# A routed transformer on one core: latent attention reordered with split query weights, the last gates split by position, expert gates turned later, turned rotary keys in a bank of their own

## The edit

- Latent layer: the query weights come as four chunks of 512 columns in place of two of 1024, and are split; the queries' products are `product3` over the split latents, and the unsplit sum `cqT` is gone. GpSimd subtracts the lower parts of `qi_1`, `uk`, `uv` and `uq_0` to `uq_2`, VectorE that of `uq_3`, behind the selection. Seven turned blocks use four banks, with the rotated keys in a bank of their own; each pair of key heads comes ahead of its two index heads; the attention's scores wait for each head's rotated query by itself.
- Gates of the last layer: the weights come as four half chunks, are split, and the residual rows are split as they are turned; the products are `product3`. VectorE and ScalarE split the chunks between the two tiles of positions.
- Gates of the first layer: the splits of `cin0_0` and `cin1` stand ahead of the turned second tile on VectorE; on ScalarE `cin1` stands behind the first sigmoid.
- First expert: the gates are turned behind the second of four down weights, into banks 0 and 1.

```diff
     out["pT"] = np.ascontiguousarray(a["p_2"][:, 0].transpose(0, 2, 1))
-    for n, kt, width in (("mlp_in", KT, 256), ("mlp_out", 4, 512), ("ple_proj", 2, D), ("ple_gate", KT, 512)):
+    for n, kt, width in (("mlp_in", KT, 256), ("mlp_out", 4, 512), ("ple_proj", 2, D)):
         out["w_" + n] = np.stack([blocks(w, kt, width) for w in a["w_" + n + "_2"]])
+    out["w_ple_gate0"], out["w_ple_gate1"] = (blocks(a["w_ple_gate_2"][l], kt, 512) for l, kt in ((0, KT), (1, 4)))
     ab = a["w_in_ab_2"][0].reshape(D, 6, 512)
...
     odd = np.concatenate([CNOPE + rotated, CNOPE + (rotated ^ 16), plain])
-    out["w_uq"] = blocks(np.stack([uq[:, :, 0][:, :, even], uq[:, :, 1][:, :, odd]], 2).reshape(CQ, -1), 3, D)
+    out["w_uq"] = blocks(np.stack([uq[:, :, 0][:, :, even], uq[:, :, 1][:, :, odd]], 2).reshape(CQ, -1), 3, 512)
     qi = a["w_qi_2"][0].reshape(CQ, IDX_HEADS, 64)
...
                       None if last < 1 else (rows_ready, ROWS[f"dn{l}"] + 3 + h), True)
-            for i in range(2):
-                chunk(f"pg{l}{i}", d["w_ple_gate"][l, 0, i], KT, 512,
-                      (gemm_ready, GROUP[f"ple{l}"] + 3 + i))
+            for h in range(2):
+                for u in range(1 + l):
+                    chunk(f"pg{l}{h}{u}", d[f"w_ple_gate{l}"][u, h], KT // (1 + l), 512,
+                          (gemm_ready, GROUP[f"ple{l}"] + 3 + h) if u == l else None, l == 1)
         for i, n in enumerate(("aq", "ak", "av", "bq", "bk", "bv")):
...
         chunk("uv", d["w_uv"][0, 0], 2, D, (gemm_ready, GROUP["uv"] + 4), True)
-        for i in range(2):
-            chunk(f"uq{i}", d["w_uq"][0, i], 3, D, (gemm_ready, GROUP["uq"] + 8 * i + 8))
+        for i in range(4):
+            chunk(f"uq_{i}", d["w_uq"][0, i], 3, 512, (gemm_ready, GROUP["uq"] + 4 * i + 4), True)
         second_layer_chunks(1, d["w_oc"])
         def slot(name):
...
                 src = turn_bank(end, t, j)[:, :].rearrange("p (k q) -> p k q", k=4)
+                if mul is None and parts:
+                    hi, lo = (x[:, 4 * j:4 * j + 4, t * P:(t + 1) * P] for x in (hn_hi, gate_lo))
+                    link(dve.tensor_copy(hi, src))
+                    dve.tensor_tensor(lo, src, hi, ALU.subtract).then_inc(hn_made, 1)
+                    continue
                 if mul is None:
...
                 norm_dve(dve, end, 1)
+            if before_last is not None:
+                before_last(dve)
             turned_tile(dve, end, 1, mul, parts)
...
         def turned_gates_act(act):
...
                 act.wait_ge(pgt_ready, g + 1)
-                act.copy(PgT.rearrange("p e l -> p (e l)")[:, 512 * g:512 * g + 512], bank[2 + g % 2][:, :]).then_inc(pgt_done, 1)
+                act.copy(PgT.rearrange("p e l -> p (e l)")[:, 512 * g:512 * g + 512], bank[g % 2][:, :]).then_inc(pgt_done, 1)
         def route_pe(pe):
...
                     pe.wait_ge(pgate_done, 2 * e + t + 1)
-                    last = pe.transpose(bank[2 + g % 2][:, i * P:(i + 1) * P], pick_g[:, (2 * e + t) % NE], ident)
+                    last = pe.transpose(bank[g % 2][:, i * P:(i + 1) * P], pick_g[:, (2 * e + t) % NE], ident)
                 last.then_inc(pgt_ready, 1)
         def route_pool(pool):
...
                         pe.wait_ge(gather_read, 2 * KT)
-                        turn_gates(pe)
             pe.wait_ge(hid_done, e + 2)
-            if first:
-                pe.wait_ge(pgt_done, 8)
             for b in range(4):
...
                 last.then_inc(expert_used if n < 3 else down_ready, 1)
+                if first and n == 1:
+                    turn_gates(pe)
             pe.wait_ge(yo_done, e + 2)
+            if first:
+                pe.wait_ge(pgt_done, 8)
             pe.wait_ge(pg_staged, 2 * e + 2)
...
         def expert_act(act, e, e2):
...
             act.activation(sg[:, e2, :], bank[0][:, :], ACT.Silu).then_inc(gate_acted, 1)
+            act.wait_ge(hid_turned, e + 1)
+            act.copy(hidT[:, e2, :], bank[2][:, :]).then_inc(hid_copied, 1)
             if type(e) is int and e == 0:
                 turned_gates_act(act)
-            act.wait_ge(hid_turned, e + 1)
-            act.copy(hidT[:, e2, :], bank[2][:, :]).then_inc(hid_copied, 1)
             act.wait_ge(down_ready, e + 1)
...
                 dve.tensor_scalar(xg[:, e], xgT[:, HALF + e], 1.0, None, ALU.mult).then_inc(xg_staged, 1)
+            dve.wait_ge(gate_acted, e + 2)
+            dve.wait_ge(up_ready, e + 1)
+            dve.tensor_tensor(hid[:, e, :], bank[1][:, :], sg[:, e, :], ALU.mult).then_inc(hid_done, 1)
             dve.wait_ge(pgt_done, 1)
...
                 dve.tensor_scalar(pg[p0:p0 + 64, e, half, :], PgT[p0:p0 + 64, e, :], 1.0, None, ALU.mult).then_inc(pg_staged, 1)
-            dve.wait_ge(gate_acted, e + 2)
-            dve.wait_ge(up_ready, e + 1)
-            dve.tensor_tensor(hid[:, e, :], bank[1][:, :], sg[:, e, :], ALU.mult).then_inc(hid_done, 1)
...
         hid_s = rm.take(HID_BUFS, L)
+        gate_lo = parts_in_work("gate_lo", [P, KT, L], rm.at)
+        assert rm.at + KT * L <= WORK - 2 * L - TT * D - 512
         tmpm = xnm.rearrange("p t (h n) -> p (t h) n", h=2)
...
                 split_upper(act, u)
-            close_act(act, MLP + 3 * l, rows_ready, [ROWS[f"dn{l}"] + j + 1 for j in range(4)], tmpm)
+            for t in range(TT):
+                post_act(act, MLP + 3 * l, rows_ready, [ROWS[f"dn{l}"] + j + 1 for j in range(4)], tmpm, t)
+                if l == 1:
+                    for u in range(2):
+                        split_upper(act, f"pg{l}{t}{u}")
+        def before_gates(dve):
+            split_lower(dve, "cin0_0")
+            split_lower(dve, "cin1")
         def mlp_dve(dve, l):
...
             dve.wait_ge(grow_loaded, 16 * (2 * l + 2))
-            close_dve(dve, MLP + 3 * l, tmpm)
+            if l == 0:
+                close_dve(dve, MLP + 3 * l, tmpm, before_last=before_gates if l == 0 else None)
+                return
+            end = MLP + 3 * l
+            for h in range(2):
+                gained(dve, end, tmpm, 0, h)
+            residual(dve, end, tmpm, 0)
+            turned_tile(dve, end, 0, parts=True)
+            for u in range(2):
+                split_lower(dve, f"pg{l}0{u}")
+            for h in range(2):
+                gained(dve, end, tmpm, 1, h)
+            for u in range(2):
+                split_lower(dve, f"pg{l}1{u}")
+            residual(dve, end, tmpm, 1)
+            turned_tile(dve, end, 1, parts=True)
         def split_early_pool(pool, l):
...
                     n = GROUP[f"ple{l}"] + 2 * t + h
-                    wait_chunk(pe, f"pg{l}{h}")
-                    wg = slot(f"pg{l}{h}")
                     pe.wait_ge(gemm_freed, n - 3)
+                    if l == 0:
+                        wait_chunk(pe, f"pg{l}{h}0")
+                        wg = slot(f"pg{l}{h}0")
                     for k in range(KT):
...
                             wait_turned(pe, end, (2, 2, 3, 4)[2 * t + k // 4])
-                        last = pe.matmul(bank[n % 4][:, :], hn[:, k, t * P:(t + 1) * P], wg[:, k, :], start=k == 0, stop=k == KT - 1)
+                        if l == 0:
+                            last = pe.matmul(bank[n % 4][:, :], hn[:, k, t * P:(t + 1) * P], wg[:, k, :], start=k == 0, stop=k == KT - 1)
+                            continue
+                        if k % 4 == 0:
+                            wg = split_chunk(pe, f"pg{l}{h}{k // 4}")
+                        last = product3(pe, bank[n % 4][:, :], [x[:, k, t * P:(t + 1) * P] for x in (hn_hi, gate_lo)],
+                                        [x[:, k % 4, :] for x in wg], k == 0, k == KT - 1)
+                        if t == 1 and k == 3:
+                            last.then_inc(chunk_used, 1)
                     last.then_inc(gemm_ready, 1)
...
                 split_upper(act, "cin0_0")
-                split_upper(act, "cin1")
             act.wait_ge(gemm_freed, n)
...
                 for h in range(2):
+                    if l == 0 and t == 0 and h == 1:
+                        split_upper(act, "cin1")
                     if l == 0 and t == 1 and h == 1:
...
         def ple_dve(dve, l):
-            if l == 0:
-                split_lower(dve, "cin0_0")
-                split_lower(dve, "cin1")
             link = stepper(dve, dve_step)
...
         cct = r9.take(TT, CW)
-        cqT = r9.take(3, L)
-        latT_hi, latT_lo = (parts_in_work(n, [P, 5, L], r9.at + 5 * L * i) for i, n in enumerate(("latT_hi", "latT_lo")))
-        oTc = work[:, r9.at:r9.at + KT * L].rearrange("p (k l) -> p k l", k=KT)
-        r9.take(2, 5, L)
         krep = r9.take(TT, P)
...
         kiT = r9.take(L)
+        assert r9.at >= AFTER_N + KT * L
+        latT_hi, latT_lo = (parts_in_work(n, [P, 5, L], r9.at + 5 * L * i) for i, n in enumerate(("latT_hi", "latT_lo")))
+        oTc = work[:, r9.at:r9.at + KT * L].rearrange("p (k l) -> p k l", k=KT)
+        r9.take(2, 5, L)
         wi = r9.take(TT, IDX_HEADS)
...
```

(62 more changed lines are left out.)

## What the kernel has to compute

```python
def second_block(x, p, ...):
    h = x
    for i in range(2):
        hn = rms(h, g_mix_pre[i])
        y = mixer_ab(hn, ...) if i % 2 == 0 else mixer_c(hn, pos, ...)
        h = h + rms(y, g_mix_post[i])
        hn = rms(h, g_mlp_pre[i])
        y = jnp.square(jax.nn.relu(hn @ w_mlp_in[i])) @ w_mlp_out[i]
        h = h + rms(y, g_mlp_post[i])
        gate = jax.nn.sigmoid(h @ w_ple_gate[i])
        h = h + gate * (p[i] @ w_ple_proj[i])
    return h

def mixer_c(h, pos, w_in, g_cq, g_ckv, w_uq, w_qi, w_uk, w_uv, w_out):
    cq, ckv, krope, kidx, widx = split_cols(h @ w_in, (384, 256, 32, 64, 8))
    cq, ckv = rms(cq, g_cq), rms(ckv, g_ckv)
    q = (cq @ w_uq).reshape(Bn, S, 16, 64 + 32)
    q_lat = jnp.einsum('bshd,chd->bshc', q[..., :64], w_uk)
    q_full = jnp.concatenate([q_lat, rope(q[..., 64:], pos)], axis=-1)
    k_rope = rope(krope[:, :, None, :], pos)[:, :, 0]
    kv = jnp.concatenate([ckv, k_rope], axis=-1)
    qi = partial_rope((cq @ w_qi).reshape(Bn, S, 8, 64), pos)
    ki = partial_rope(kidx[:, :, None, :], pos)[:, :, 0]
    # per query: score = sum over 8 heads of wi * relu(qi . ki), causal;
    # the 64 best keys are kept; softmax attention of 16 heads over them;
    # o_lat @ w_uv, then @ w_out
```

## Baseline

| | |
|---|---|
| median of three runs | 2330.2 us |
| the profiled execution, its own time | 2326.68 us |
| its span | 2324.9 us, 26591 instructions |
| mean granted TensorE clock | 0.909 of full speed |
| PE (TensorE matmul) busy | 1899.7 us, 82% |
| DVE (VectorE) busy | 876.3 us, 38% |
| ACT (ScalarE) busy | 718.0 us, 31% |
| POOL (GpSimd) busy | 193.3 us, 8% |
| chain that ended last | PE 53%, DMA 36%, DVE 6%, ACT 3% of the span |
| HBM traffic | 616.52 MB read, mean 266 GB/s |

### Profiler output for the unedited kernel

The page is one execution under the profiler, slowest core; times in us unless marked ns, Lnnn a source line. Parts: engine busy times, 40 slices in busy tenths (PEclk is TensorE's granted clock), DMA queues, the critical chain, the costliest instruction groups (busy, mean ns, idle before and its releaser), DMA issues.

```text
span 2324.9 us, 26591 instructions
## 1 busy us (share of the span) xinstructions
PE 1899.7 (82%) x10688; PEld 1176.4 (51%) x10688; DVE 876.3 (38%) x1603; ACT 718.0 (31%) x1250; POOL 193.3 (8%) x195
## 2 busy tenths in 40 slices
PE   6999999999986556565656666667989999889998
PEld 5766787789941111111111111116748885757885
DVE  4354877865640000000000000006547744746743
ACT  4243577665320000000000000004445533455531
POOL 1100121261020000000000000001000000210000
PEclk9999999999988888878787878788989999999999
DMA  8543333445789999999999999993505553504552
GB/s 353 212 142 140 101 120 125 133 124 197 273 364 428 428 428 428 428 428 428 428 428 428 428 428 428 429 428 149 192 19 186 186 181 152 184 30 172 182 198 109
DMA packets 66289, 618.99 MB, mean 266 GB/s; under 512 B 8064, under 2 KB 16768, under 8 KB 21648
## 3 DMA queue, kind: packets, MB, share of 16 engines
q1 hardware_dynamic: 54592, 598.98, 64.2%
q10 hardware_dynamic: 9248, 10.49, 1.8%
q0 software_dynamic: 2352, 8.19, 1.0%
HBM read 616.52 MB, written 1.11 MB: 266 GB/s over the span
## 4 chain that ended last, share of the span: by engine, by line
PE 53%; DMA 36%; DVE 6%; ACT 3%; issue 1%; POOL 0%; SPq 0%; DVEq 0%; ACTq 0%; POOLq 0%
DMA ring<-in_w_edown 17%; DMA ring<-in_w_eup 17%; PE bank L505 9%; PE bank L507 9%; PE bank L506 9%; PE bank L2746 5%; PE bank L2748 3%; PE bank L2583 2%; PE bank L593 2%; PE bank L2608 2%; PE bank L2852 2%; PE bank L1203 1%; PE bank L1779 1%; PE bank L1111 1%; DVE ring_parts L476 1%
## 5 line engine op out<-in xcount | busy, mean ns | idle before, releaser
L470 ACT CAST ring_parts<-ring 128x2048 fp32r<-128x2048 f32 (+3 forms) x143 | 263.1, 1842 | 178.3 <-DMA ring<-in_w_mlp_out 86.7
L476 DVE TENSOR_TENSOR ring_parts<-ring,ring_parts 128x2048 fp32r<-128x2048 f32 (+2 forms) x115 | 257.7, 2246 | 160.1 <-ACT ring_parts L470 155.5
L2656 DVE TENSOR_TENSOR work<-bank,work 128x512 f32<-128x512 f32 x14 | 9.7, 691 | 802.4 <-PE bank L2583 802.4
L2583 PE MATMUL bank<-ring,work 128*32 128x512 f32 x1024 | 169.1, 794 | 135.8 <-DMA ring<-in_w_egate 72.1
L2608 PE MATMUL bank<-ring,work 128*32 128x512 f32 x1024 | 176.4, 826 | 100.8 <-DMA ring<-in_w_edown 93.9
L487 POOL TENSOR_TENSOR ring_parts<-ring,ring_parts 128x512 fp32r<-128x512 f32 x100 | 131.5, 1347 | 1273.5 <-ACT ring_parts L470 1273.5
L2583 PE MATMUL bank<-work 128*32 128x512 f32 x1024 | 149.4, 714 | 70.7 <-DMA work<-in_w_eup 60.9
L505 PE MATMUL bank<-hT_hi,ring_parts 128*128 128x256 f32 (+2 forms) x584 | 196.4, 336 | 0.3 <-issue 0.3
L507 PE MATMUL bank<-hT_hi,ring_parts 128*128 128x256 f32 (+2 forms) x584 | 187.1, 320 | 0.0
L506 PE MATMUL bank<-hT_lo,ring_parts 128*128 128x256 f32 (+2 forms) x584 | 186.9, 320 | 0.0
L2746 PE MATMUL bank<-hn_parts,ring_parts 128*128 128x512 f32 x512 | 178.1, 392 | 0.1
(11 more groups left out here) (402 smaller groups left out, 3361.9 us busy)
## 6 DMA issues: line engine op xcount, KB each, us to landing
ring<-in_w_edown SPq DMA_DIRECT2D x64, 2048.0 KB, 26.3
work<-in_w_eup SPq DMA_DIRECT2D x33, 2048.0 KB, 25.9
ring<-in_w_egate SPq DMA_DIRECT2D x33, 2048.0 KB, 25.9
work<-in_w_egate SPq DMA_DIRECT2D x31, 2048.0 KB, 25.8
ring<-in_w_eup SPq DMA_DIRECT2D x31, 2048.0 KB, 26.1
ring<-in_w_mlp_in SPq DMA_DIRECT2D x32, 1024.0 KB, 4.9
ring<-in_w_mlp_out SPq DMA_DIRECT2D x32, 1024.0 KB, 4.9
ring<-in_w_ada SPq DMA_DIRECT2D x12, 2048.0 KB, 9.3
```

The source lines that it names most:

```text
L470: act.copy(halves_of(name, ring_parts)[1], halves_of(name, ring)[0]).then_inc(hi_made, 1)
L476: dve.tensor_tensor(lo, halves_of(name, ring)[0], hi, ALU.subtract).then_inc(lo_made, 1)
L2583: last = pe.matmul(bank[which][32 * n:32 * n + 32, :], rows[:, 2 * c + k2, :], w[:, k2, 512 * n:512 * n + 512], start=c == 0 and k2 == 0, ...
```

## Timing with the edit

The kernel now needs 0.66% less time.

The changed kernel takes 2315.9 us in the median of six runs (2312.8 to 2319.2), against 2330.6 us for the kernel before (six runs, 2326.8 to 2338.5). The ratio is 0.9934, with a 95% interval of 0.9915 to 0.9952: 14.8 us less, and at least 11 us less by the interval. 2313.5 us had been predicted.

What follows compares the result with a forecast made beforehand. TensorE was taken to pace the kernel where the change acts, except experts bound by weights at 428 GB/s. Experts 4, first gates 4, latent 5, last gates 3.7: 2330.2 - 16.7 = 2313.5 us, between 2304 and 2323 8 times in 10.

Steps and rivals of the forecast that it cites:

- First gates, forecast 4 us: First layer's gates: VectorE's 4.20 us of splits move into its waits for TensorE, the next gate product hides the rest: 4 us.
- Latent layer, forecast 5 us net: Latent layer: cheaper query products, an earlier attention and less VectorE work, minus GpSimd's slowing of VectorE: net 5 us.
- the forecast 3.4 us: Query products: 48 plain ones costing 20.73 us become 144 rounded ones costing 17.3 us, 3.4 us less.
- forecast as 1 us given back: Latent layer: GpSimd has four more chunks to split, which may slow VectorE's index loop: minus 1 us.
- forecast as 1 us won: Latent attention: it no longer waits for the last rotated query, 1 us less.
- the forecast 1.5 us: Latent layer: VectorE loses a sum and a split in front of the index queries, 1.5 us less.
- Experts, forecast 4 us: First expert: later gate turning frees down weights' slots sooner; half of 8.7 us stream idling before the plateau recovered: 4 us.
- Last gates, forecast 3.7 us: Last layer's gates: 96 products take 22.1 us instead of 28.0; after 2.2 us given back, 3.7 us less.
- two stretches of 13.99 us: Last gates: the plain products' time before the change, counted as 28.0 us in all.
- gave back 2.2 us: Last gates: four half chunks must be loaded and split in order, and the second position's residual queues behind: minus 2.2 us.
- the strongest way to a slower kernel in the forecast: Latent layer: late query weight splits lose 15 us, experts' stream gains nothing, ending at 2337 us; slower had chance 0.04.

## Afterwards

### Why the prediction came out right, and where its steps were off

**The main cause.** The kernel became 14.8 us faster (2330.6 to 2315.9 us) by four gains in four stretches, and the larger part is waits taken away, not cheaper products. The largest piece against the kernel before is the first layer's gates: the stretch from their first to their last product fell from 35.3 to 29.9 us, and with this one edit in the kernel before, the whole took 2323.8 us in place of 2329.9 us measured beside it. The latent layer gave 4.7 us (108.6 to 103.9 us), the experts' stream 3.1 us (891.1 to 888.0 us, means of three and five profiles), the last gates 2.6 us (54.5 to 51.9 us, means of three and five). These add to 15.8 us, against 14.8 us of the medians. That they are so near is in part chance: whole executions of one kernel differ by 6 us, and the stretch between the experts and the first gates, whose program is the same, took 361.6 us in the profile of the kernel before and 364.9 us in that of the changed one (364.0 to 365.7 us in all six kernels with at least three of the parts, and 361.6 us in both kernels with none or one of them), in part at a lower clock in the first layer's attention. Whether the change causes this is open.

The forecast of the whole, 16.7 us less, is near because its misses cancel in part: against the stretches the first gates were forecast 1.4 us too small and the other three 0.3, 0.9 and 1.1 us too large.

**First gates, forecast 4 us for taking 4.20 us of VectorE's splits from the chain: right in mechanism, too small, 5.4 us.** The wait for the norm, 3.5 us before, went as forecast. What was missed is the clock: behind that wait TensorE ran in part at the lower clock, with a granted mean of 0.82 from 1957.6 to 1967 us; the turn of blocks took 1.22 us and the product's sixteen instructions 8.44 us. Without the wait the clock stays at 1.00 and they take 0.87 and 6.87 us. With the splits put back into the changed kernel the wait was 3.5 us again and the product took 8.56 us. So of the 5.4 us, 3.5 us are standing and 1.9 us slow running behind the wait (0.35 us in the turn, 1.57 us in the product). The Trainium skill's page "TensorE: Matmul & The Clock Gate" (section "What's actually happening") has the clock set by how busy the engine has been, half rate when it stood idle; by that rule, this trace agrees here: 0.82 behind the wait, 1.00 without. The length of a wait alone does not tell the clock behind it: in the changed kernel's last gates a wait of 1.9 us was followed by 0.58.

**Latent layer, forecast 5 us net: the sum was near (4.7 us), its terms were not.** The products did get cheaper, though by less than the forecast 3.4 us: the query stretch fell from 20.7 to 17.9 us, 2.8 us, because the last of the four weight chunks was split by VectorE only behind the selection and TensorE waited 0.65 us for it. Of that only 1.8 us came through: with plain queries in the new order the layer took 105.7 us against 103.9 us. GpSimd's extra splits held VectorE's index loop (it adds up the index scores of eight heads before the keys are selected), whose steps took up to 1.26 us until 2004 us. This had been forecast as 1 us given back, and it was 1.1 us: the queries start 52.9 us behind the gates in place of 51.8 us with plain queries. The attention's wait for the last rotated query was forecast as 1 us won; it went, but ScalarE's table load of 1.28 us, which had hidden behind it, then stood on the chain, and 0.4 us was left: the queries end 8.7 us earlier than before and the first exponential starts 9.1 us earlier. The order itself carried more than the forecast 1.5 us: the layer in its old form behind the shortened gates took 109.8 us (mean of two kernels) against 105.7 us in the new order with plain queries, 4.1 us, of which 1.3 us is the lower clock under the index queries of the old form in these two; against the kernel before it is 2.9 us. Part of that, too, is the contention: the first eight steps of the index loop took 6.4 us in the kernel before, beside GpSimd's splits, and 4.4 us with plain queries in the new order, where those splits are over by then. The forecast counted GpSimd only as a loss; how much of the order's gain this is, no run separates.

The Trainium skill's page "SBUF — State Buffer" (section "Who interferes with whom") says that a VectorE instruction with two inputs in SBUF contends with a GpSimd instruction that reads SBUF, and that one with at most one input in SBUF does not, outside the modes that use both ports. This trace agrees: beside GpSimd's splits multiply-adds with both inputs in SBUF took up to 1.26 us and not 0.37, while a product with one input from a PSUM bank took 0.43 us in the same time, and 0.42 us without the splits.

**Experts, forecast 4 us as half of the idle time in one slice: right mechanism, somewhat too large, 3.1 us.** The stream's pause at 692 to 698 us is gone, since the first two down weights are used 8 us earlier and free their memory. By its three slices of 2 us (279, 8 and 254 GB/s in place of 428) that pause was worth 3.5 us. The other idle time of that slice, near 660 us, is the loads of the first expert, which wait for its first gate product in both kernels. Reading transfers in 2 us slices would have told the two apart.

**Last gates, forecast 3.7 us: 2.6 us in the mean of five profiles, 1.4 us in the changed kernel's own.** The forecast took two stretches of 13.99 us; by the chain they are 13.73 and 13.99 us, 0.3 us less. The cheaper products are there (0.23 us each, against 0.43 us for each half of a plain one). The forecast gave back 2.2 us because the chunks must be loaded and split in order; what it had left out is that the first half chunk is loaded only when the down product has freed its slot, so its landing and two splits (6.5, 1.9 and 2.3 us) ended 1.9 us after the last down product, and behind that wait TensorE ran 4.1 us at a granted clock of 0.58. In the four other profiles with split gates that chunk was there 4.8 to 5.1 us after its issue, TensorE waited 0.2 to 0.4 us in front of the first product, and the granted clock was 1.00.

That the split products might come too late and make the latent layer slower, the strongest way to a slower kernel in the forecast, did not happen: it was 1.8 us faster with them than without.

### What to carry to other kernels

A wait of the matmul engine may cost more than its length, as the product behind it can run at the lower clock: the 3.5 us of standing here were worth 5.4 us. So look first for another engine's work that stands between a product and what the next product needs and that could run while the matmul engine is busy; moving two splits earlier gave more than making all query products a seventh cheaper. Products made cheaper by splitting their weights pay on the engines that split: of 2.8 us saved on TensorE 1.8 us were left, and where the operand is loaded late, its landing and two splits come onto the chain. Where a stage is bound by a transfer stream, look for gaps in that stream in fine slices, and count only the gap that the change closes.

### What the runs showed of the hardware that was not expected

- The same program behind the same waits ran at different clocks: the first index queries, behind waits of 1.8 and 1.2 us with a turn of 0.4 us between them, were granted 0.72, 0.51 and 0.53 in three executions, and took 5.9, 7.1 and 7.0 us. And 1.9 us of waiting at 2282 us in the changed kernel, behind 14.8 us of work without a gap, was followed by 0.58, while behind the norm's 3.5 us in the kernel before it was 0.82.
- The first layer's attention, the same program in all eight kernels, took 45.9 and 46.0 us at a granted clock of 0.70 in the two kernels with none or one of the parts, and 47.2 to 47.8 us at 0.64 to 0.68 in the other six; why is open.
- Small VectorE copies suffer from GpSimd too: in the changed kernel a copy of 128x128 took 1.36 us and two of 128x64 took 1.19 and 1.20 us beside GpSimd's splits; before, without them, 0.23, 0.20 and 0.20 us. TensorE then waited 1.9 us for the lower part of the latents behind these copies; the kernel before has a wait of 1.8 us for the latents' lower part too, so this was no net loss that the runs show.
- The first half chunk of the last gates took 6.5 us from its issue to the start of its split in the changed kernel, and 4.8, 4.9, 5.0 and 5.1 us in the four other profiles with split gates; why is open.
